# Weight units loaded one by one, and another order of low halves on GpSimd and ScalarE

## The diff under test

Every unit now has a transfer of its own, with a semaphore of its own ring slot, issued once the low half of the unit that its slot held is made. On GpSimd, in the first head of the mixer, the low half of the first convolution tile is made ahead of the head's low half instead of behind it. On ScalarE, in the merge, the weight unit of the sixth step is split ahead of the merged tile's high half instead of behind it.

```diff
--- before.py
+++ after.py
@@ -363,7 +363,6 @@
 
         loaded = sem("loaded")
         x_loaded = [sem(f"x_loaded{g}") for g in range(KT // 4)]
-        first_loaded = sem("first_loaded")
         msum_added = sem("msum_added")
         msumhi_ready = sem("msumhi_ready")
         msumlo_ready = sem("msumlo_ready")
@@ -387,7 +386,7 @@
         bias_loaded = sem("bias_loaded")
         pos_loaded = sem("pos_loaded")
         gk2_loaded = sem("gk2_loaded")
-        raw_ready = [sem("raw_ready0"), sem("raw_ready1")]
+        raw_ready = [sem("raw_ready%d" % k) for k in range(RING)]
         hi_ready = sem("hi_ready")
         lo_ready = sem("lo_ready")
         unit_done = sem("unit_done")
@@ -590,32 +589,35 @@
                 sp.dma_start(x[:, 4 * g:4 * g + 4, :], x_in[:, 4 * g:4 * g + 4, :]).then_inc(x_loaded[g], 16)
 
             load_x(0)
-            sp.dma_start(raw[:, 0, :], stream_in[0, :, 0:UNIT]).then_inc(first_loaded, 16)
+            sp.dma_start(raw[:, 0, :], stream_in[0, :, 0:UNIT]).then_inc(raw_ready[0], 16)
             load_x(1)
-            sp.dma_start(raw[:, 1, :], stream_in[1, :, 0:UNIT]).then_inc(raw_ready[0], 16)
+            sp.dma_start(raw[:, 1, :], stream_in[1, :, 0:UNIT]).then_inc(raw_ready[1], 16)
             load_x(2)
             load_x(3)
-            sp.dma_start(raw[:, 2:4, :], stream_in[0:2, :, UNIT:2 * UNIT].rearrange("u p n -> p u n"))\
-                .then_inc(raw_ready[1], 16)
-            sp.wait_ge(lo_ready, 2)
-            sp.dma_start(raw[:, 0:2, :], stream_in[2].rearrange("p (u n) -> p u n", u=2)).then_inc(raw_ready[0], 16)
+            sp.dma_start(raw[:, 2, :], stream_in[0, :, UNIT:2 * UNIT]).then_inc(raw_ready[2], 16)
+            sp.dma_start(raw[:, 3, :], stream_in[1, :, UNIT:2 * UNIT]).then_inc(raw_ready[3], 16)
+
+            def load_unit(u, s, source, half):
+
+                sp.wait_ge(lo_ready, u - RING + 1)
+                sp.dma_start(raw[:, s, :], stream_in[source, :, half * UNIT:(half + 1) * UNIT])\
+                    .then_inc(raw_ready[s], 16)
+
+            def load(n, slot, source):
+
+                for half in range(2):
+                    load_unit(2 * n + half, 2 * slot + half, source, half)
+
+            def load_halves(n, slot, first, half):
+
+                for k in range(2):
+                    load_unit(2 * n + k, 2 * slot + k, first + k, half)
+
+            load(2, 0, 2)
             sp.dma_start(v_bias[:, :, :].rearrange("p h v -> p (h v)"),
                          v_bias_in.to_broadcast([P, M_HEADS * M_DV])).then_inc(bias_loaded, 16)
             sp.dma_start(pos_i[:, :], positions_in.to_broadcast([P, T])).then_inc(pos_loaded, 16)
-            sp.wait_ge(lo_ready, 4)
-            sp.dma_start(raw[:, 2:4, :], stream_in[3].rearrange("p (u n) -> p u n", u=2)).then_inc(raw_ready[1], 16)
-            def load(n, slot, source):
-
-                sp.wait_ge(lo_ready, 2 * n - 2)
-                sp.dma_start(raw[:, 2 * slot:2 * slot + 2, :],
-                             stream_in[source].rearrange("p (u n) -> p u n", u=2)).then_inc(raw_ready[slot], 16)
-
-            def load_halves(n, slot, source, half):
-
-                sp.wait_ge(lo_ready, 2 * n - 2)
-                sp.dma_start(raw[:, 2 * slot:2 * slot + 2, :],
-                             stream_in[source, :, half * UNIT:(half + 1) * UNIT].rearrange("u p n -> p u n"))\
-                    .then_inc(raw_ready[slot], 16)
+            load(3, 1, 3)
 
             latent_at = LATENT // 2
             mla_at = base["mla"][0][0] // 2
@@ -624,7 +626,7 @@
                 for c in range(2):
                     load(2 * i + c, c, 2 * i + c)
             for c, (pair, half) in enumerate(((0, 0), (1, 0), (2, 0), (0, 1), (1, 1), (2, 1))):
-                load_halves(latent_at + c, c % 2, slice(latent_at + 2 * pair, latent_at + 2 * pair + 2), half)
+                load_halves(latent_at + c, c % 2, latent_at + 2 * pair, half)
                 if c == 3:
                     sp.wait_ge(unit_done, LATENT)
                     for n in range(KEY_CHUNKS):
@@ -635,8 +637,7 @@
             with sp.Fori(0, A_HEADS // 4) as i:
                 load(8 * i + mla_at, 0, 8 * i + (mla_at + KEY_CHUNKS + 2))
                 for half in range(2):
-                    load_halves(8 * i + (mla_at + 1 + half), 1 - half,
-                                bass.ds(8 * i + (mla_at + KEY_CHUNKS), 2), half)
+                    load_halves(8 * i + (mla_at + 1 + half), 1 - half, 8 * i + (mla_at + KEY_CHUNKS), half)
                 for c in range(3, 8):
                     load(8 * i + (mla_at + c), c % 2, 8 * i + (mla_at + KEY_CHUNKS + c))
             with sp.Fori(mla_end // 2, (N_CHUNKS - KEY_CHUNKS) // 2) as i:
@@ -1223,8 +1224,7 @@
                 high(u, s, use, is_pad(name, i, j + RING))
 
             def high(u, s, use, pad=False):
-                if s % 2 == 0:
-                    act.wait_ge(raw_ready[s // 2], 16 * use + 16)
+                act.wait_ge(raw_ready[s], 16 * use + 16)
                 if not isinstance(u, int) or u >= RING:
 
                     act.wait_ge(unit_done, u - RING + 1)
@@ -1276,10 +1276,10 @@
 
             for k in range(KT):
                 if k == 2:
-                    act.wait_ge(first_loaded, 16)
+                    act.wait_ge(raw_ready[0], 16)
                     nc.scalar.activation(low_columns(w_hi, 0), low_columns(raw, 0), ACT.Copy).then_inc(hi_ready, 1)
                 if k == 6:
-                    act.wait_ge(raw_ready[0], 16)
+                    act.wait_ge(raw_ready[1], 16)
                     nc.scalar.activation(w_hi[:, 1, :], raw[:, 1, :], ACT.Copy).then_inc(hi_ready, 1)
                 if k == 12:
                     high(2, 2, 0)
@@ -1392,11 +1392,11 @@
             with act.Fori(0, KT // 2) as i:
                 for j in range(12):
                     m, jj = divmod(j, 6)
+                    split("merge", i, j)
                     if jj == 5:
                         act.wait_ge(merged_ready, FREE + 2 * i + m + 1)
                         nc.scalar.activation(mg_hi[:, 2 * i + m, :], merged[:, :], ACT.Copy)\
                             .then_inc(mghi_ready, 1)
-                    split("merge", i, j)
                     if jj in (1, 3):
 
                         n = jj // 2
@@ -2646,18 +2646,31 @@
 
             gp.affine_select(out=future[:, :], in_=future[:, :], compare_op=ALU.is_gt, fill=0.0, base=0,
                              pattern=[[-1, P]], channel_multiplier=1).then_inc(const_ready, 1)
-            with pool.Fori(0, M_HEADS) as i:
+            def head_squares(i):
                 pool.wait_ge(hsq_ready, i + 1)
                 gp.tensor_tensor(h_sum[:, :], h_sq[:, 0, :], h_sq[:, 1, :], ALU.add).then_inc(hsum_ready, 1)
+
+            def head_low(i):
                 pool.wait_ge(hmhi_ready, i + 1)
                 gp.tensor_tensor(hm_lo[:, bass.ds(2 * i, 2), :], hm[:, :, :],
                                  hm_hi[:, bass.ds(2 * i, 2), :].bitcast(fp32), ALU.subtract)\
                     .then_inc(hmlo_ready, 1)
-                for n in range(2):
-                    pool.wait_ge(ychi_ready, 2 * i + n + 1)
-                    gp.tensor_tensor(yc_lo[:, 2 * i + n, :], cz[:, :],
-                                     yc_hi[:, 2 * i + n, :].bitcast(fp32), ALU.subtract)\
-                        .then_inc(yclo_ready, 1)
+
+            def conv_low(i, n):
+                pool.wait_ge(ychi_ready, 2 * i + n + 1)
+                gp.tensor_tensor(yc_lo[:, 2 * i + n, :], cz[:, :],
+                                 yc_hi[:, 2 * i + n, :].bitcast(fp32), ALU.subtract)\
+                    .then_inc(yclo_ready, 1)
+
+            head_squares(0)
+            conv_low(0, 0)
+            head_low(0)
+            conv_low(0, 1)
+            with pool.Fori(1, M_HEADS) as i:
+                head_squares(i)
+                head_low(i)
+                conv_low(i, 0)
+                conv_low(i, 1)
 
             with pool.Fori(0, KT // 2) as i:
                 for m in range(2):
```

## What the kernel has to compute

```python
hn = rmsnorm(h, norm_mix_g)
proj = hn @ w_in + b_in
(q, k, v, o_pre, i_pre, f_pre, cb, cc, ch, gm_pre, gc_pre) = jnp.split(proj, offs, axis=-1)
...
hm = mlstm_chunkwise(q, k, v, i_pre, f_pre)      # 4 heads, chunks of 64
hm = hm * lax.rsqrt(jnp.mean(hm * hm, axis=-1, keepdims=True) + EPS)
...
y_m = (hm * mlstm_head_g * sigmoid(o_pre)) @ w_branch_m
y_c = (cb * causal_dwconv(cc * ch, conv_w)) @ w_branch_c
merged = sigmoid(gm_pre) * y_m + sigmoid(gc_pre) * y_c
h = h + merged @ w_out
u = causal_dwconv(rmsnorm(h, norm_ffn_g) @ w_up, ffn_conv_w, ffn_conv_b)
gate, val = jnp.split(u, 2, axis=-1)
h = h + (silu(gate) * val) @ w_down
x = rmsnorm(h, norm_out_g)
x = x + rms_norm(gla_mixer(rms_norm(x, l0_pre_norm), ...), l0_post_norm)
x = x + rms_norm(mla_mixer(rms_norm(x, l1_pre_norm), positions, ...), l1_post_norm)
```

## Where the time went without the edit

| | |
|---|---|
| timed runs | 2152.45 us median (2117.16 to 2153.42) |
| the profiled execution, timed | 2114.88 us |
| its span | 2113.2 us |
| TensorE busy | 2079.5 us, 98% |
| VectorE busy | 1329.5 us, 63% |
| ScalarE busy | 1160.9 us, 55% |
| GpSimd busy | 232.1 us, 11% |
| DMA, queue of the weights | 392.85 MB in 57360 packets, 52.2% of 16 engines |
| granted TensorE clock, mean | 0.995 of full speed |

### Its profile

The page is one execution under the profiler, slowest core; times in us unless marked ns, Lnnn a source line. Parts: engine busy times, 40 slices in busy tenths (PEclk is TensorE's granted clock), DMA queues, the critical chain, the costliest instruction groups (busy, mean ns, idle before and its releaser), DMA issues.

```text
span 2113.2 us, 46049 instructions
## 1 busy us (share of the span) xinstructions
PE 2079.5 (98%) x17505; PEld 2045.2 (97%) x17505; DVE 1329.5 (63%) x1787; ACT 1160.9 (55%) x1567; POOL 232.1 (11%) x278
## 2 busy tenths in 40 slices
PE   8999999999999999999999999999999999999997
PEld 7999999999999999999999999989999998999997
DVE  7766665555557777777775555566656548766644
ACT  6555454555546656555564545465545546566643
POOL 0000000010110111111111101101010210111111
PEclk9999999999999999999999999999999999999999
DMA  6455545545555555555555555545455555544453
GB/s 237 160 181 184 191 163 196 198 180 198 183 195 201 197 194 186 196 198 187 191 197 198 220 218 201 216 165 181 167 187 179 178 180 178 180 160 159 159 179 139
DMA packets 57579, 394.00 MB, mean 186 GB/s; under 512 B 6177, under 2 KB 6305, under 8 KB 12210
## 3 DMA queue, kind: packets, MB, share of 16 engines
q1 hardware_dynamic: 57360, 392.85, 52.2%
q10 hardware_dynamic: 162, 0.36, 0.0%
HBM read 391.09 MB, written 2.10 MB: 186 GB/s over the span
## 4 chain that ended last, share of the span: by engine, by line
PE 87%; DVE 4%; DMA 3%; ACT 3%; issue 2%; SPq 0%; POOL 0%; DVEq 0%; ACTq 0%; POOLq 0%
PE acc L672 26%; PE acc L674 25%; PE acc L673 25%; DMA raw<-stream_in 3%; PE tok L713 2%; PE tok L715 2%; PE tok L714 2%; DVE w_lo L1765 2%; ACT w_hi L1236 1%; PE att L1145 1%; PE att L1146 0%; PE att L994 0%; PE att L1163 0%; PE att L983 0%; PE att L1153 0%
## 5 line engine op out<-in xcount | busy, mean ns | idle before, releaser
L1765 DVE TENSOR_TENSOR w_lo<-raw,w_hi 128x1024 fp32r<-128x1024 f32 x730 | 888.6, 1231 | 616.7 <-ACT w_hi L1236 614.0
L1236 ACT ACTIVATE w_hi<-raw 128x1024 fp32r<-128x1024 f32 x729 | 755.7, 1057 | 527.0 <-PE acc L674 309.7
L672 PE MATMUL acc<-n_hi,w_hi 128*128 128x256 f32 x3350 | 931.7, 278 | 3.8 <-DVE cz L1893 3.1
L673 PE MATMUL acc<-n_lo,w_hi 128*128 128x256 f32 x3350 | 927.2, 277 | 0.0
L674 PE MATMUL acc<-n_hi,w_lo 128*128 128x256 f32 x3350 | 927.0, 277 | 0.0
L672 PEld LDWEIGHTS acc<-n_hi,w_hi 128*128 128x128 f32 x3350 | 630.9, 188 | 6.0 <-issue 4.6
L673 PEld LDWEIGHTS acc<-n_lo,w_hi 128*128 128x128 f32 x3350 | 630.7, 188 | 0.3
L674 PEld LDWEIGHTS acc<-n_hi,w_lo 128*128 128x128 f32 x3350 | 630.7, 188 | 0.0
L672 PE MATMUL acc<-f_hi,w_hi 128*128 128x256 f32 x688 | 189.9, 276 | 0.0
L673 PE MATMUL acc<-f_lo,w_hi 128*128 128x256 f32 x688 | 189.9, 276 | 0.0
L674 PE MATMUL acc<-f_hi,w_lo 128*128 128x256 f32 x688 | 189.9, 276 | 0.0
(11 more groups left out here) (425 smaller groups left out, 3099.0 us busy)
## 6 DMA issues: line engine op xcount, KB each, us to landing
raw<-stream_in SPq DMA_DIRECT2D x367, 1024.0 KB, 4.8
x<-x_in SPq DMA_DIRECT2D x4, 512.0 KB, 7.9
key_raw<-stream_in SPq DMA_DIRECT2D x2, 1024.0 KB, 10.4
out<-x SPq DMA_DIRECT2D x8, 256.0 KB, 2.1
raw<-stream_in SPq DMA_DIRECT2D x2, 512.0 KB, 7.0
v_bias<-v_bias_in SPq DMA_DIRECT2D x1, 512.0 KB, 6.3
par<-params_in ACTq DMA_DIRECT2D x1, 287.0 KB, 5.0
pos_i<-positions_in SPq DMA_DIRECT2D x1, 128.0 KB, 6.1
```

The costliest lines, as they stand in the source:

```text
L672: nc.tensor.matmul(out, w_hi[:, s, wc], hi[:, k, :], start=first, stop=False)
L673: nc.tensor.matmul(out, w_hi[:, s, wc], lo[:, k, :], start=False, stop=False)
L1236: nc.scalar.activation(w_hi[:, s, :], raw[:, s, :], ACT.Copy).then_inc(hi_ready, 1)
L1765: nc.vector.tensor_tensor(w_lo[:, s, :], raw[:, s, :], w_hi[:, s, :].bitcast(fp32), ALU.subtract).then_inc(lo_ready, 1)
```

## A guess before measuring

The prediction took TensorE, busy for 98% of the span, as the bound. Gains of about 3, perhaps 2 and 1 us, summed as 5 to 6 off the profiled 2114.88 us, gave 2109; it predicted 2110 us, between 2100 and 2148.

## Timing with the edit

The edit hardly moved the run time (-0.45%).

| | before | after |
|---|---|---|
| timed runs, all six of each | 2152.45, 2153.42, 2117.16, 2114.72, 2155.87, 2114.89 us | 2104.19, 2105.18, 2107.88, 2105.13, 2105.49, 2105.03 us |
| median | 2134.80 us | 2105.15 us |
| profiled execution, timed / its span | 2114.88 / 2113.2 us | 2104.19 / 2102.5 us |

The comparison gives a ratio of 0.9955, 95% interval [0.9943, 0.9967]. The executions of before fall in two groups 40 us apart, and the ratio takes the lower group alone: a gain of 9.5 us (0.0045 of 2115.6, the mean of its three), between 7 and 12. The medians differ by 29.65 us, as after has no run in an upper group.

A forecast was written before the change was run, and what follows sets the result against it.

The forecast's parts named there:

- What bounds the kernel: Whole kernel: TensorE, busy for 98% of the span; of 34 us idle, only waits within reach can be won.
- The first head: First head of the mixer: GpSimd's new order removes VectorE's 2.9 us wait and most of TensorE's for cz, about 3 us.
- The merge: Start of the merge: TensorE waits 2.7 us for sig_c; loads of one unit landing sooner end perhaps 2 us.
- ScalarE's order: Merged tile's order on ScalarE: wins nothing, as TensorE does not wait there.
- Elsewhere: Rest of the kernel: earlier loads may win 1 us.
- the three terms: About 3 us in the first head, perhaps 2 at the merge's start, 1 elsewhere; sum given as 5 to 6 us.
- The spread: Timed runs of before lie between 2117 and 2153 us; the same spread can show after, so the range reaches upwards.
- The way to the other side: Weight stream: twice as many, smaller transfers could stop keeping up, adding about 70 us, to 2180; slower by over 2%: 3%.

## Looking back

### Why the prediction was right in place and wrong in size

The main cause, outright: the change removed three breaks in TensorE's stream, one in the first head of the mixer and two where the merge begins. In the profiled executions that is 7.0 of the 10.7 us that after is shorter (60 to 120 us: 3.7; 300 to 345 us: 3.3). The timed runs give 9.5 us against the shorter executions of before. The rest of the distance between the medians, 2134.80 against 2105.15 us, comes from the longer executions of before, 40 us above the others; the changed kernel showed none. Their likely cause is the waits of the merge, for there TensorE can fall from one matmul per 113.3 ns to one per 117.8 ns and stay there for 9000 matmuls: with a break of 0.67 us put back into the changed kernel at that place, it took 2147.37 us for 2105.15. No trace of a longer execution of before was taken, so for before itself this is inferred.

- **What bounds the kernel.** Said: TensorE with hardly any idle time, so that only its waits can be won. That was right for the profiled execution. Before it was idle for 34 us, after for 26.5 (2102.5 less 2076.0), and the 8.7 us before the first matmul stayed.
- **The first head.** Said: GpSimd's order removes VectorE's wait of 2.9 us and gives about 3 us. The place and the wait were right. The stretch gave 3.7 us, and not by GpSimd's order alone: with the two new orders alone, and pairs of 1 MB, it gave 1.8 us, with transfers of one unit alone, and the old orders, 2.0. VectorE was late for two reasons, its own low halves and GpSimd. The wait's row is also smaller than what the break costs: the row has 3.1 us, while the starts lie 3.34 us apart there, and 24 matmuls on two starts lie 0.39 us apart.
- **The merge.** Said: 2 us, by transfers of one unit. The transfers alone give all of it, but it is 3.3 us: 1.1 and 2.2 us between starts, and about 0.1 us of slow restart behind each, where the waits add up to 2.7. Said too: a pair lands in 4.8 us and lasts TensorE 5.4, so the stream already keeps up, and no wait for it costs anything. That holds on average only and contradicts the 2 us that the same sum gives to earlier loads: ScalarE of before waited for weights 94 times, 192.6 us in all, and here such waits reached TensorE.
- **ScalarE's order.** Said: it wins nothing, as TensorE does not wait there. This step was wrong. With the weight unit split ahead of the merged tile's high half, and nothing else changed, the second wait of the merge, 1.9 us by its row, was gone. ScalarE's wait of 3.06 us for the merged tile was off TensorE's path at that moment and on it ten microseconds later, by way of three late splits, VectorE and the next transfer. It wins nothing more once every unit has its own transfer, as those alone give the 3.3 us.
- **Elsewhere.** Said: 1 us. It was 3.7 us (10.7 less 7.0): 0.5 before 60 us, 0.7 between 1360 and 1735 us, 2.7 between 1735 and 1975 us, less 0.2 at the end. This step of the sum failed most: the term was the most undersized. It holds the small waits near 1457, 1770, 1870, 1921 and 1973 us, worth 0.4 to 0.5 us each by the starts, and one of 0.8 us near 1744 us for ScalarE's `square`; with the transfers alone these gains come too, the one near 1770 us smaller. About 0.5 us more near 1745 us is a shorter stretch at half clock, which the change did not bring. Together the three terms came to 5 to 6 us where the timed runs give 9.5, from 7 to 12.
- **The spread.** Said: the same spread as before can show after. It did not in 13 runs: six of after, six with its transfers alone and one with the transfers issued in pairs all lie between 2104 and 2108.5 us. Of 22 timed runs of before 9 lay between 2152 and 2158 us, and with the two orders alone, which leave the first wait of the merge, 2 of 4 lay at 2153 and 2154 us. The forecast took that spread for noise. It started its sum from the profiled 2114.88 us and so came to 2110, 42 us under the first median of before, without saying where such a step would come from. The spread looks like a cost of the merge's waits, and it did not come back once they were gone. For before this is inferred, as its profiled execution is one of the short ones. The change of rate itself is shown in two other traces, at the same place: the kernel with ScalarE's order alone (2157.05 us) and the changed kernel with the break of 0.67 us. The wait of the first head has no part in it: in all eight traces the matmuls ran at 113.3 ns between 270 us and the merge, whatever had happened near 98 us.
- **The way to the other side.** Transfers of half the size might not keep up. They do: the queue's share of the engines rose from 52.2% to 56.8% for the same bytes, in 108288 packets for 57360. A transfer takes 4.6 us from issue to landing where one of twice the size took 4.8, so it hardly lands sooner; it is signalled without its partner. The Trainium skill, in "DMA: Bandwidth & Descriptors", section Bandwidth, says to batch transfers to 1 MiB or more for at least 75% of the peak bandwidth. Here transfers of half that cost the kernel nothing, for the queue was not what bound it. The Trainium skill's "Perfetto Trace Analysis", section DMA Optimizations, says that splitting transfers may let work finish sooner where the DMA engines are generally idle. The runs agree in the outcome, though these engines were not idle but had 43% of their time left.

### What to carry to other kernels

When repeated executions of a kernel fall in two groups, don't call it noise before two traces have been set against each other, matmul by matmul: here a rate of TensorE picked up at a wait of about 1 us and kept for a millisecond cost 40 us, the distance between the groups. So a short wait ahead of a long unbroken stream can be worth removing for more than its length. And an engine's wait off the critical path is to be followed through what it makes late, split, low half, transfer, before it is priced at nothing.

### What the runs showed of the hardware that was not expected

TensorE streamed the same weight-load and matmul pairs (128x256, fp32) at two steady rates at the same full granted clock: one per 113.3 ns, with starts 112 to 115 ns apart, or one per 117.8 ns, 116 to 120 apart. From behind the last wait of the merge to about 1355 us (about 1400 us at the slower rate), more than 9000 matmuls, the rate never changed in any trace. It changed at three kinds of places: at a wait; behind a few matmuls of other operands or shapes, with TensorE never idle (in every trace the matmuls with `kT` and `qT` near 113 to 121 us were followed by the rate of 113.3 ns); and at one start that came late, also without idle time (near 1649 us of after two starts lie 164 ns apart, with 113 ns ahead of them and 118 behind, for 731 matmuls). By their times, with one trace of each, a break of 0.67 us put into the merge of the changed kernel gave 117.8 in four runs of four, one of 2.18 us 113.3 in four of four, and kernels without a wait in the merge 113.3 in 13 of 13. By the times of before and of the kernel with the orders alone, waits that depended on transfers of 1 MB went either way. The Trainium skill, in "TensorE: Matmul & The Clock Gate", section Back-to-back issue gap, has 262 cycles at 2.4 GHz for 256 columns as the gap of isolated matmuls. That makes an estimate of 109 ns, and both rates measured here are slower.

Some stretches ran at the slower rate in before and after alike, among them the last product with the output weights of latent attention:

```profile
2010.00:2080.00 70.00, 70.00 (x597) 70.00 (x596) 28.32 (x24) 33.15 (x51) 9.60 (x13) 1.00 0.54 177
```

70/597 is 117.3 ns. Whether a break ahead of it would bring it to 113.3 was not tried.
